# A hybrid decoder layer: row norms, gate projections and sample work regrouped in the lead-in

## The diff under test

Row blocks 1, 2 and 3 are loaded by ScalarE's queue at the start, block 3 into a buffer of its own; blocks 2 and 3 are normalized and transposed at the end of slot -3 instead of in slots -2 and -1. The gate weights are issued when the x/B/C weights are in, without waiting for rows. In slot -1 all ten x/B/C/v groups come ahead of the three gate projections, in the bank order, on TensorE and on ScalarE. In negative slots a second pair of evictions comes ahead of the SiLUs of the first pair. The samples' convolution on VectorE moves from the middle to the end of slot -1.

```diff
-    XROW = (1, 2, NCH + 3)
-    xrow = {1: x_tok[0]..., 2: zy[0][:, 0:D]}
+    XROW = (1, 2, 3, NCH + 3)
+    xrow = {1: x_tok[0]..., 2: zy[0][:, 0:D],
+            3: x_tok[1][:].rearrange("p j c -> p (j c)").bitcast(F32)[:, 0:D]}
...
+    SLOT_ORDER = (("g", 0), ("g", 1), ("z", 0), ("g", 2), ("p", 0), ("g", 3), ("z", 1), ("g", 4), ("g", 5), ("z", 2),
+                  ("g", 6), ("g", 7), ("p", 1), ("g", 8), ("g", 9))
+    LEAD_ORDER = [("g", i) for i in range(10)] + [("z", b) for b in range(3)]
     for c in SLOTS:
-        for what, i in (("g", 0), ("g", 1), ("z", 0), ...):
+        for what, i in (LEAD_ORDER if c == -1 else SLOT_ORDER):
...
# TensorE
             elif c == -3 and point == "end":
                 for q in range(4):
                     smp_pool_history(e, q)
+                for r in (2, 3):
+                    for half in range(2):
+                        hn_transpose(e, r, half)
...
-                gate_mm(e, c, 0)
+                if c != -1:
+                    gate_mm(e, c, 0)
# the same for gate_mm 1 and 2
...
-                hn_transpose(e, c + 4, 0)
+                if c not in (-2, -1):
+                    hn_transpose(e, c + 4, 0)
# the same for half 1
...
                 group_mm(e, c, 9)
+                if c == -1:
+                    for b in range(3):
+                        gate_mm(e, c, b)
...
# ScalarE
             elif c == -3 and point == "end":
+                for r in (2, 3):
+                    hn_square(e, r)
+                    rstd(e, r - 4)
+                    hn_scale(e, r)
...
-            elif c == -2 and point == "rows":
-                e.wait_ge(*w_x_in.total())
-                e.dma_start(out=xrow[2], in_=x_p[256:384, :]).then_inc(*xrow_ld[1].did())
...
-            e.dma_start(out=xrow[1], in_=x_p[128:256, :]).then_inc(*xrow_ld[0].did())
+            for r in (1, 2, 3):
+                e.dma_start(out=xrow[r], in_=x_p[r * 128:(r + 1) * 128, :]).then_inc(*xrow_ld[r - 1].did())
...
-                hn_square(e, c + 4)
-                rstd(e, c)
+                if c not in (-2, -1):
+                    hn_square(e, c + 4)
+                    rstd(e, c)
...
-                gate_silu(e, c, 0)
+                if c != -1:
+                    gate_silu(e, c, 0)
                 group_tap(e, c, 2)
+                if c < 0:
+                    group_tap(e, c, 3)
                 group_silu(e, c, 0)
                 group_silu(e, c, 1)
-                pool_scale_out(e, c, 0)
-                group_tap(e, c, 3)
-                hn_scale(e, c + 4)
-                gate_silu(e, c, 1)
+                if c >= 0:
+                    pool_scale_out(e, c, 0)
+                    group_tap(e, c, 3)
+                if c not in (-2, -1):
+                    hn_scale(e, c + 4)
+                if c != -1:
+                    gate_silu(e, c, 1)
                 group_tap(e, c, 4)
+                if c < 0:
+                    group_tap(e, c, 5)
                 group_silu(e, c, 2)
                 group_silu(e, c, 3)
-                group_tap(e, c, 5)
+                if c >= 0:
+                    group_tap(e, c, 5)
...
+                if c == -1:
+                    group_tap(e, c, 8)
+                    group_tap(e, c, 9)
+                    for b in range(3):
+                        gate_silu(e, c, b)
                 smp_scalar(e, c, "end")
...
# VectorE
             elif c == -3 and point == "end":
                 for q in range(4):
                     smp_pool_history2(e, q)
+                for r in (2, 3):
+                    for half in range(2):
+                        hn_evict(e, r, half)
...
-            elif c == -1 and point == "c23":
-                smp_conv(e)
             elif c == -1 and point == "end":
                 smp_decay_sums(e)
+                smp_conv(e)
                 vector_copy(e, 2)
...
# GpSimd, in slot -2
         def load_gate(e):
             e.wait_ge(*w_x_in.total())
-            e.wait_ge(*xrow_ld[1].after())
-            e.wait_ge(*xin_ld.after(3))
             for kc in range(8):
                 e.dma_start(out=w_z_sb[:, kc, :], ...)
```

More of the change, by code:

```diff
@@ L218, in build_pass @@
     xin_ld = signal("xin_ld", 16)
-    xrow_ld = [signal(f"xrow_ld{i}", 16) for i in range(3)]
+    xrow_ld = [signal(f"xrow_ld{i}", 16) for i in range(4)]
     xres_ld = signal("xres_ld", 16)
@@ L399, in build_pass @@
     CONV_ORDER = (14, 15, 0, 1, 2, 3, 4, 5, 12, 13, 6, 7, 8, 9, 10, 11)
-    XROW = (1, 2, NCH + 3)
-    xrow = {1: x_tok[0][:].rearrange("p j c -> p (j c)").bitcast(F32)[:, 0:D], 2: zy[0][:, 0:D]}
+    XROW = (1, 2, 3, NCH + 3)
+    xrow = {1: x_tok[0][:].rearrange("p j c -> p (j c)").bitcast(F32)[:, 0:D], 2: zy[0][:, 0:D],
+            3: x_tok[1][:].rearrange("p j c -> p (j c)").bitcast(F32)[:, 0:D]}
     xrow[NCH + 3] = xrow[1]
@@ L422, in next_tile @@
         return t if 0 <= t < NT1 else None
+    SLOT_ORDER = (("g", 0), ("g", 1), ("z", 0), ("g", 2), ("p", 0), ("g", 3), ("z", 1), ("g", 4), ("g", 5), ("z", 2),
+                  ("g", 6), ("g", 7), ("p", 1), ("g", 8), ("g", 9))
+    LEAD_ORDER = [("g", i) for i in range(10)] + [("z", b) for b in range(3)]
     PROJ = []
     for c in SLOTS:
-        for what, i in (("g", 0), ("g", 1), ("z", 0), ("g", 2), ("p", 0), ("g", 3), ("z", 1), ("g", 4), ("g", 5), ("z", 2),
-                        ("g", 6), ("g", 7), ("p", 1), ("g", 8), ("g", 9)):
+        for what, i in (LEAD_ORDER if c == -1 else SLOT_ORDER):
             if (what == "g" and next_tile(c) is not None) or (what == "z" and is_chunk(c + 1)) or \
@@ L958, in _ @@
                 state_mm(e, c, 1)
-                gate_mm(e, c, 1)
+                if c != -1:
+                    gate_mm(e, c, 1)
                 y_transpose(e, c - 1, 2)
@@ L967, in _ @@
                 chan_transpose(e, c, 3 if c % 2 else None)
-                gate_mm(e, c, 2)
+                if c != -1:
+                    gate_mm(e, c, 2)
                 smp_tensor(e, c, "z2")
@@ L971, in _ @@
                 smp_tensor(e, c, "small")
-                hn_transpose(e, c + 4, 1)
+                if c not in (-2, -1):
+                    hn_transpose(e, c + 4, 1)
                 smp_tensor(e, c, 6)
@@ L1088, in chan_tok @@
             elif t == 1 and q == 0:
+                e.wait_ge(*hn_tr.after(3, 1))
                 e.wait_ge(*z_st.after())
@@ L1340, in _ @@
             for c in SLOTS:
-                smp_scalar(e, c, "rows")
                 exp_sums(e, c)
@@ L1344, in _ @@
                 chan_tok(e, c - 1, 2 if c % 2 == 0 else None)
-                group_tap(e, c - 1, 8)
+                if c:
+                    group_tap(e, c - 1, 8)
                 decay_exp(e, c, 1)
                 smp_scalar(e, c, "e1")
-                group_tap(e, c - 1, 9)
+                if c:
+                    group_tap(e, c - 1, 9)
                 smp_scalar(e, c, "head")
@@ L1374, in _ @@
                     group_silu(e, c - 1, 7)
-                gate_silu(e, c, 0)
+                if c != -1:
+                    gate_silu(e, c, 0)
                 group_tap(e, c, 2)
+                if c < 0:
+                    group_tap(e, c, 3)
                 group_silu(e, c, 0)
                 group_silu(e, c, 1)
-                pool_scale_out(e, c, 0)
-                group_tap(e, c, 3)
-                hn_scale(e, c + 4)
-                gate_silu(e, c, 1)
+                if c >= 0:
+                    pool_scale_out(e, c, 0)
+                    group_tap(e, c, 3)
+                if c not in (-2, -1):
+                    hn_scale(e, c + 4)
+                if c != -1:
+                    gate_silu(e, c, 1)
                 group_tap(e, c, 4)
+                if c < 0:
+                    group_tap(e, c, 5)
                 group_silu(e, c, 2)
                 group_silu(e, c, 3)
-                group_tap(e, c, 5)
+                if c >= 0:
+                    group_tap(e, c, 5)
                 smp_scalar(e, c, "t5")
-                gate_silu(e, c, 2)
+                if c != -1:
+                    gate_silu(e, c, 2)
                 smp_scalar(e, c, "z2")
@@ L1527, in hn_evict @@
             wait(e, hn_tr, c, half)
-            wait(e, proj_mm, "g", c - 5, 9)
-            wait(e, proj_mm, "z", c - 5, 2)
+            if c != 3:
+                wait(e, proj_mm, "g", c - 5, 9)
+                wait(e, proj_mm, "z", c - 5, 2)
             e.tensor_tensor(hnT[t % 2][:, half * 4:half * 4 + 4, j * 128:(j + 1) * 128],
@@ L1793, in _ @@
                     sample_gated(e)
-                hn_evict(e, c + 4, 0)
+                if c not in (-2, -1):
+                    hn_evict(e, c + 4, 0)
                 window_mean(e, c, 1)
                 window_mean(e, c, 3)
-                hn_evict(e, c + 4, 1)
+                if c not in (-2, -1):
+                    hn_evict(e, c + 4, 1)
                 dt_bias_add(e, c)
@@ L2067, in _ @@
                     e.dma_start(out=x_smp, in_=x_s).then_inc(*end_ld.did("x"))
```

(5 more changed lines are left out.)

## What the kernel has to compute

```python
def hybrid_layer(x, pos0, h0, conv_buf, pool_buf, ffn_buf, ...weights):
    hn = rmsnorm(x, norm1_w)                       # rows of 1024
    proj = hn @ w_in                               # 1024 x 4120
    z, xbc, dt_raw, v = split(proj)                # 1536 | 2048 | 24 | 512
    xbc, conv_new = causal_dwconv(xbc, conv_buf, conv_w, conv_b)   # width 4
    xs, bm, cm = split(silu(xbc))
    dt = softplus(dt_raw + dt_bias)
    y_ssd, h_new = ssd_scan(xs, dt, -exp(a_log), bm, cm, h0)       # chunks of 128
    y_ssd = group_rmsnorm((y_ssd + d_skip * xs) * silu(z))
    y_pool, pool_new = pool_mixer(v, pool_buf, pos0, pool_w, pool_scale)
    x = x + concatenate([y_ssd, y_pool]) @ w_out
    u, ffn_new = causal_dwconv(rmsnorm(x, norm2_w) @ w_up, ffn_buf, ...)   # width 3
    gate, val = split(u)
    return x + (silu(gate) * val) @ w_down, h_new, conv_new, pool_new, ffn_new
# run for x_prompt (fresh states) and x_sample (given states); a final rmsnorm of both
```

## Baseline

| | us |
|---|---|
| median of 3 runs | 1249.53 (1246.66 to 1249.89) |
| profiled execution | 1249.9 |
| its span on the slowest core (cores: 1235.4 to 1248.3) | 1248.3 |
| TensorE busy (matmuls) | 1093.1 (88%) |
| VectorE busy | 888.4 (71%) |
| ScalarE busy | 843.3 (68%) |
| GpSimd busy | 451.5 (36%) |

### One profiled run, no edit

How to read it: one execution, slowest core, us unless ns; L and a number is a source line. 1 busy time by engine, 2 the same in 40 slices (tenths; PEclk the granted TensorE clock), 3 DMA queues, 4 the chain that set the end, 5 groups by cost and what they waited for, 6 DMA issues and landing times. The chain is left out here.

```text
span 1248.3 us, 30271 instructions; the slowest of 8 cores (1235.4 to 1248.3 us)
## 1 busy us (share of the span) xinstructions
PE 1093.1 (88%) x8103; PEld 647.8 (52%) x8103; DVE 888.4 (71%) x1687; ACT 843.3 (68%) x1864; POOL 451.5 (36%) x923
## 2 busy tenths in 40 slices
PE   3278878888998888989897889999999899989996
PEld 2156556666666666666564434444445344545542
DVE  2237778888888888888776439936993699268852
ACT  3178768787787778778786158846884588467731
POOL 4112444455344453554354048502550264013300
PEclk9979989999999999999999899999999999989999
DMA  9671292222212121122169759613002300221012
GB/s 161 122 98 34 45 164 74 73 77 85 76 47 86 53 94 69 53 77 78 52 132 180 147 133 161 110 68 135 1 1 84 119 1 2 85 77 35 2 46 85
DMA packets 55690, 100.66 MB, mean 81 GB/s; under 512 B 8065, under 2 KB 35641, under 8 KB 55412
## 3 DMA queue, kind: packets, MB, share of 16 engines
q0 software_dynamic: 20640, 30.07, 16.6%
q1 hardware_dynamic: 34166, 65.64, 16.1%
q10 hardware_dynamic: 718, 3.02, 0.8%
HBM read 104.09 MB, written 25.76 MB: 104 GB/s over the span
## 5 line engine op out<-in xcount | busy, mean ns | idle before, releaser
L2477 PE MATMUL ps<-hnA,WA 128*128 128x512 bf16 x1408 | 311.8, 382 | 8.4 <-DVE hnA L2242 6.0
L2235 DVE SCALAR_TENSOR_TENSOR A<-R,vecB,A 128x512 f32<-128x512 f32 x352 | 243.8, 748 | 36.3 <-ACT A L2381 29.7
L2477 PEld LDWEIGHTS ps<-hnA,WA 128*128 128x128 bf16 x1408 | 136.8, 98 | 172.6 <-issue 14.6
L1464 DVE SCALAR_TENSOR_TENSOR Acc<-Rst,vecA,Acc 128x256 f32<-128x256 f32 x384 | 172.3, 514 | 53.7 <-ACT Acc L1051 43.2
L2364 POOL COPY halo<-R 128x2 f32<-128x2 f32 x176 | 85.0, 483 | 285.3 <-ACT R L2380 279.2
L490 PE MATMUL ps<-hnA,WA 128*128 128x256 bf16 x1280 | 172.3, 282 | 10.8 <-ACT Acc L1051 9.7
L2290 PE MATMUL ps<-w_dn_sb,actT 128*128 128x512 bf16 x704 | 155.3, 379 | 1.8 <-DVE actT L2226 1.8
L490 PEld LDWEIGHTS ps<-hnA,WA 128*128 128x128 bf16 x1280 | 124.6, 101 | 39.3 <-issue 16.4
L2380 ACT ACTIVATE R<-ps 128x512 f32<-128x512 f32 x176 | 105.2, 598 | 55.6 <-PE ps L2477 42.3
L2381 ACT ACTIVATE A<-ps,vecB 128x512 f32<-128x512 f32 x176 | 136.2, 774 | 0.0
L1820 POOL COPY Rst<-halo 128x3 f32<-128x3 f32 x128 | 30.7, 242 | 275.1 <-DVE Acc L1464 259.6
(11 more groups left out here) (263 smaller groups left out, 1926.6 us busy)
## 6 DMA issues: line engine op xcount, KB each, us to landing
WA<-w_up POOLq DMA_DIRECT2D x10, 1024.0 KB, 19.4
xres<-x_p SPq DMA_DIRECT2D x16, 512.0 KB, 5.0
x2s<-xres SPq DMA_DIRECT2D x16, 512.0 KB, 2.8
WA<-x2s SPq DMA_DIRECT2D x16, 512.0 KB, 4.2
y_p<-WA SPq DMA_DIRECT2D x16, 512.0 KB, 2.7
xin<-x_p SPq DMA_DIRECT2D x14, 512.0 KB, 4.4
Hs<-st_ssm SPq DMA_DIRECT2D x48, 128.0 KB, 2.1
ssm_s<-Hs SPq DMA_DIRECT2D x48, 128.0 KB, 1.7
```

Of the source, the lines that this page charges most:

```text
L1464: e.scalar_tensor_tensor(Acc[n % 6], Rst[n % 4][:, k:k + T1], cw(k, CONV_ORDER[n % 16]), Acc[n % 6], ALU.mult, ALU.add).then_inc(*conv_dve ...
L2235: e.scalar_tensor_tensor(At(half, fc), Rt(half, fc)[:, k:k + T2], fw(k, cc), At(half, fc), ALU.mult, ALU.add).then_inc(*up_dve.did(t, fc, ...
L2477: m = e.matmul(ps[:, 2 * half + fc % 2, :].rearrange("p (a b) -> p a b", a=2), w_up_of(kc, cc), hnA[:, :, kc, :], start=kc == 0, stop=kc == 7)
```

## Expected

Until the first decay matmul, DMA and then a thinly filled pipeline were taken to bound the kernel. +5 -5 -5 -1.7 -3 = -9.7, taken as -9 for overlap: 1240.5 us, between 1235 and 1247; faster 0.82.

## On the chip

Run time went down by 0.6%.

| | before | after |
|---|---|---|
| median, us | 1249.71 (1246.66 to 1250.66, 4 runs) | 1241.96 (1240.36 to 1242.48, 4 runs) |
| ratio to before, 95% interval | | 0.994 (0.992 to 0.996) |
| profiled span, slowest core | 1248.3 | 1240.8 |

In some executions the cores of one die are granted a lower clock and the program takes some 30 to 130 us longer; all times, ratios and mean spans given here are of the other executions. Each ratio is to the kernel before, run beside the kernel that it is given for, so ratios compare better than times do.

The account below looks back on a forecast made before the run.

Parts of the forecast that it names:

- Rows in the first load: First load, ahead of the lead-in: 1.05 MB of added rows cost at most 6.6 us at 160 GB/s, taken as +5.
- row wait, square and root: Lead-in, row block 2: removing ScalarE's 3.16 us row wait and about 2 us of square and root saves 5 us.
- ScalarE's work on block 3: Lead-in: removing this work, together with the scale of block 2, saves about 5 us, judged by the 1.06 us square.
- the gate wait of 1.69 us: Gate matmuls, wait ending at 85.14 us: weights issued near 56 us land near 84, before they are needed; saves 1.7 us.
- The clock: Lead-in matmuls: a denser TensorE should get its faster clock earlier, -3 us, estimated from the 1.87 us group of eight.
- The sample convolution: End of slot -1: the convolution, now last, hides behind the gate matmuls; no time put on it in the sum.
- The danger that the forecast named: Before the first decays: the late convolution's SiLU holds ScalarE some 4 us; with rows costing 6.6 us and overlapping savings, 1249 us.
- All gain ahead of the first chunk: Whole saving, taken as 9 us, lies before the first chunk and shifts to the end through a chain of dependent chunks.

## Looking back

### Why the prediction was right on the time, and where its sum was wrong

The forecast was 1240.5 us; measured were 1241.96 us against 1249.71 before, ratio 0.994 (0.992 to 0.996). The time was right, the sum of its steps was not: one missed, and others were mis-sized in both directions. That the sum came out near is in part luck: in the mean over the cores its steps were worth 4.7 us by the first up-projection, and not 9; the time of the slowest core fell by 7.75.

**Main cause.** The loads and the norms of row blocks 2 and 3 no longer stand in the two slots that project the first tile. With this part alone, gate projections, evictions and sample convolution standing where they stood before, the ratio was 0.9972 (0.9958 to 0.9986), some 3.5 us: about half of the gain in the time, which is the slowest core's. In the mean of the eight cores' spans it is most of the gain: 1238.1 us, against 1242.3 for the kernel before beside it and 1237.0 for the whole change. Loading the rows early while still norming them in those slots gave nothing that is clear (0.999, 0.9977 to 1.0002; mean span 1242.4 us), and issuing the gate weights early gave nothing (1.001, 0.9999 to 1.002). The rest of the gain belongs to the three reorderings. With one of them undone at a time the ratio was 0.9991 (gates), 0.9964 (sample convolution) and 0.997 (evictions), against 0.994 with all.

**Rows in the first load, forecast +5 us: +3.8.** The x/B/C weights were in at 52.50 us instead of 48.72 in the mean over the cores. The stretch from 0 to 35 us moved 181 GB/s instead of 160. With the rows loaded early but still normed in their slots, slot -2 got 3.5 us shorter and its start 3.8 us later, so the wait for the row was only moved into the wait for the weights.

**Slot -2, forecast mainly as 5 us of row wait, square and root: 8.2 us shorter** (26.49 to 18.32), in three parts that the runs took one by one: 3.5 for the row loads, 2.3 for the norm work (22.97 to 20.63), 2.3 for the order of evictions (20.63 to 18.32), on which the sum had put nothing. That last is the step from the kernel with loads and norms moved to the whole change; putting only the evictions back cost 1.7.

**Slot -1, the step that failed.** The forecast took ScalarE's work on block 3 and the gate wait of 1.69 us out of this slot. It took 29.45 us before and 30.56 after. The norm work did go, but another bound lay under it: with the rows moved and the gates still between the groups, TensorE waited 6.79 us for the gate weights on one core (2.72 to 7.58 over the eight), because its other work was done sooner while the weights, though issued 2.3 us earlier in the mean, landed no earlier (first gate matmul at 82.69 us against 82.25). That wait is the bound of this order: with the evictions reordered too, loading only half of the gate weights took slot -1 from 30.9 to 25.8 us and the kernel from 1245.86 to 1238.76. With the gates last the wait is gone, but the three gate products run in the open, 5.12 us after a 2.16 us wait for ScalarE. Both orders pay; the forecast had counted the relief and not the exposed gates. By the kernel with half the load, the order with the gates between the groups is the shorter one when its weights land in time: 25.8 us against 30.56.

**The clock, forecast -3 us for a faster clock earlier: it was not there earlier, but was lost for less time in slot -2.** On core 3 of the kernel before, the third group after the weights already took 1.03 us; behind the 3.76 us wait for ScalarE, three groups took 1.87 us each. On core 0 of the kernel after, the third took 1.55 us and the next three 1.03, and two slow ones follow behind a 2.19 us wait. First before, then after:

```profile
54.82 1.03 PE L490 MATMUL ps<-hnA,WA 128*128 128x256 bf16 x8
...
61.72 1.87 PE L490 MATMUL ps<-hnA,WA 128*128 128x256 bf16 x8
...
68.37 1.87 PE L490 MATMUL ps<-hnA,WA 128*128 128x256 bf16 x8
```

```profile
56.34 1.55 PE L493 MATMUL ps<-hnA,WA 128*128 128x256 bf16 x8
...
57.93 1.03 PE L493 MATMUL ps<-hnA,WA 128*128 128x256 bf16 x8
...
64.27 1.87 PE L493 MATMUL ps<-hnA,WA 128*128 128x256 bf16 x8 [2.19 <-ACT Acc L1065]
```

From 55 to 65 us the granted clock was 0.79 to 1.00 on the eight cores after, and 0.50 to 0.71 before. What this was worth no run isolates; it is part of the 8.2 us of slot -2.
**The sample convolution, forecast to hide behind the gates: right.** Its SiLU started at 101.00 us without a wait. The danger that the forecast named is real without the gates last: with the gates back between the groups and the convolution still last, ScalarE waited 3.23 us for it, slots 0 and 1 took 90.4 us instead of 85.9, and the kernel took 1245.96 us (0.9991). With the convolution put back too, they took 86.3. With only the convolution put back and the gates last, it stood ahead of other work of slot -1, which took 33.1 us instead of 30.56.

**All gain ahead of the first chunk: not quite.** In the mean over the cores the first decay came 3.3 us earlier, the first output projection 4.9 and the first up-projection 4.7. The 1.6 us in slots 0 and 1 were not forecast, and no run isolates them. From the output projection on it is a chain, as forecast: 539.3 us before, 539.6 after.

**What stays open.** The end is set by the slowest core. In the profiled executions the latest core's first up-projection moved 6.1 us (735.78 to 729.70), the mean's 4.7, so part of the gain in time is a smaller spread between cores. Over the runs the slowest core's span lies 4.3 and 4.1 us above the mean of the eight in two series of the kernel before, and 3.1 us after. The spread is widest in the three kernels whose TensorE waits 2.7 to 9.1 us for the gate weights: 5.4 us with only the loads and norms moved, 4.9 with only the gates put back, 6.4 with gates and convolution put back. In the other five it is 3.0 to 4.0. So the gates last may help most by taking the landing of these weights, which differs from core to core (their first gate matmul started between 79.02 and 85.14 us with only the loads and norms moved), off the slowest core's path; this is a reading, and no run isolates it.

The whole change was measured in another series of runs than its parts, and the intervals are wide. Those of the kernel with only the gates put back (0.9978 to 1.0003) and of that with gates and convolution put back (0.9963 to 0.999) are clear of that of the whole change. Those with the sample convolution back (0.9938 to 0.9991), with the evictions back (0.9955 to 0.9984) and with only the loads and norms moved (0.9958 to 0.9986) overlap with it. So the half and half is a reading of the middle values, and what the convolution's place and the order of evictions are worth in time is not settled one by one.

### What to carry to other kernels

When work is taken out of a stage, ask which wait lies next under it: here ScalarE's norm in slot -1 hid a wait of up to 7.6 us for weights, and its removal alone shortened the slot by 0.2 us only. Moving an early load forward paid here only together with its consumers: the bytes came off one wait (3.5 us) and onto another (3.8 us). A late job on an engine that runs its list in order is free only while there is other work to hide it: the late convolution cost some 4 us with the gates between the groups and nothing with the gates last, so these two reorderings belong together though they look independent.

### What the runs showed of the hardware that was not expected

- The cores of one execution get the same weight load at different times: between 46.50 and 50.76 us before, between 51.05 and 53.55 after. Before, their spans run from 1235.4 to 1248.3 us, and the longest belongs to the core whose weights came last. After, that does not hold: the core whose weights came last has a span of 1236.9 us, and the longest is 1240.8.
- A load issued beside another one on another queue did not by itself slow it. With the gate weights issued some 0.46 us behind row block 2, ScalarE's wait for that block was 2.94 to 3.04 us on four cores, as before (2.90 to 3.89), and 4.35 to 5.08 on the other four. The four with the longer wait got their x/B/C weights later (49.35 to 51.10 us, against 45.06 to 47.85); what slowed the block on them is not shown.
- The same gate weights took 27.3 to 31.4 us from issue to the first gate matmul with the row loads moved ahead, and 25.0 to 28.5 us before, so an issue 2.3 us earlier in the mean brought no earlier landing; why they took longer is not shown.
